# The last MLP of a four-layer decoder: sums that begin with x by token, and a final norm by tile of tokens

## The chip, the core and the metric

The kernel runs on one core of a Trainium2 chip. The metric is the time of one execution in device microseconds (us). Five engines work side by side and wait for each other by semaphores: TensorE (PE; its weight loads are shown apart as PEld), VectorE (DVE), ScalarE (ACT), GpSimd (POOL) and SyncE (SP), which issues nearly all DMAs here. PE writes its results into PSUM, eight banks of 128 partitions x 512 floats; all else lies in SBUF.

## What is computed

The input x has 256 tokens of 1024 features, in float32. Four layers follow; each adds a mixer's result and then an MLP's result to x, and a norm ends the program.

```python
def rmsnorm(x, gain):
    xf = x.astype(jnp.float32)
    y = xf * lax.rsqrt(jnp.mean(xf * xf, axis=-1, keepdims=True) + RMS_EPS)
    return (y * gain.astype(jnp.float32)).astype(x.dtype)

def sqrelu_mlp(h, w1, w2):
    a = jax.nn.relu(h @ w1)
    return (a * a) @ w2

    for i in range(DEPTH):
        h = rmsnorm(x, norm_mix[i])
        ...
        x = x + y.astype(x.dtype)
        x = x + sqrelu_mlp(rmsnorm(x, norm_mlp[i]), mlp_w1[i], mlp_w2[i]).astype(x.dtype)
    return rmsnorm(x, norm_final)
```

The mixers of layers 0 and 3 are gated linear attention with heads of 128, that of layer 1 is softmax attention, that of layer 2 a pooling over windows. The change concerns the end of the mixer of layer 3, the MLP of layer 3 and the final norm.

## The kernel before

**Layout.** x lives in SBUF as `xT` (L173): features on partitions, 8 blocks of 128 features, 256 tokens along the row. The second tile of 128 tokens is kept in reversed order (`token_order`, L72), which a mixer needs. `x_tok` and `y_tok` (L255, L256) are by token: tokens on partitions.

**Precision.** Each weight block is loaded as float32 (`raw`), rounded by ACT to `whi` (L974) and its rest taken by DVE as `wlo` (L1318); activations are split in the same way (`xh`, `xl`, L987 and L1329). A product is three matmuls: high by high, low by high, high by low.

**The MLP.** `mlp_up` (L566) computes a block of 512 hidden features, features on partitions, into the bank pairs `hb` and `misc`; `hidden` on ACT (L1256) and DVE (L1727) applies the norm's root, relu and the square. `mlp_down` (L596) multiplies these 512 features by 512 rows of the second weight and adds into four banks `acc[2c + t]`, by token: c is the half of the 1024 features, t the tile of tokens. The first call clears the banks (`first=True`), the others add to them for the eight blocks of the hidden layer. The last call signals `acc_ready` per bank, in the order acc[0] to acc[3].

**Order on PE at the MLP's start** (L928 to L938): the first `mlp_up`, then `ones_mm` (the sum of squares over features by a product with ones, into acc[3]), the second `mlp_up`, the first `mlp_down`, then a loop in which up and down alternate. Each engine has its own written-out order; nothing is reordered.

**Way back to features.** ACT copies the four sums to `y_tok` (L1302). PE transposes them back (`back_transposes`, L618): eight 128x128 blocks for the half c = 0 between the third and the last quarter of the last `mlp_down`, and eight for c = 1 at the end. DVE adds the transposed blocks to xT (`mlp_out`, L1775). In the mixer, DVE's `mixed` (L1696) makes the like addition for the attention's result.

**The end.** For the final norm DVE multiplies xT by the gains (`gained`, L1781), ACT squares xT (L993), PE sums the squares with ones (L948) into one bank, ACT takes Ln and Exp(-0.5 x) of 256 columns (`rms`, L1000 and L1002), DVE multiplies by the root and puts the second tile's tokens back in order (L1794), PE transposes 16 blocks to tokens (L956), DVE copies the four banks to `x_tok` (L1799), and SP stores each tile of 128 x 1024 floats (L454).

**The start.** SP loads x and five sets of gain rows (L381 to L386); PE transposes the rows to columns (L632) when all five are there, and DVE copies them to `gains` (L1349).

## Time and profile before

| what | value |
|---|---|
| time, median of 3 runs (lowest to highest) | 1246.8 us (1245.49 to 1247.59) |
| time of the profiled execution | 1245.68 us |
| span of the profiled execution, first to last instruction | 1243.4 us |
| instructions | 17205 |
| HBM read, written | 200.52 MB, 1.06 MB (162 GB/s over the span) |
| mean granted clock of TensorE | 0.988 of full speed |

The profiled execution's time is 2.28 us longer than its span. A row of a timeline gives the start, the duration, the engine, the line, the operation with its output and inputs, the shape, and in brackets the idle time ahead of it with what ended it. Consecutive instructions of one line are merged ("x8"); the duration is then that from the first start to the last end. Matmuls are pipelined, so that of two that follow each other the second starts before the first has ended: what one costs on PE is the step from start to start. A float32 product is two records on PE, a transpose one, a product of the split weights one.

### The profile page before, as it was taken

What the parts mean: (1) busy time and instruction counts of PE and PEld (TensorE: products, weight loads), DVE (VectorE), ACT (ScalarE), POOL (GpSimd) and SP (SyncE); (2) the same over time, 40 slices, a digit from 0 to 9 for tenths busy, and PEclk for the clock granted to TensorE, in tenths of its full rate; (3) what the DMA queues carried; (4) which work ended last, traced back from release to release, by engine and by line L of the source; (5) the groups of instructions that cost most, each with busy time, mean ns of one, the idle gap of its engine ahead of it and who ended that gap; (6) DMA issues with size and microseconds to landing.
All of it is one profiled execution on the core that took longest, in us unless ns stands there. A gap on an engine that the chain in (4) does not pass through costs nothing.

```text
span 1243.4 us, 17205 instructions
## 1 busy us (share of the span) xinstructions
PE 1189.7 (96%) x6867; PEld 1040.1 (84%) x6867; DVE 798.5 (64%) x808; ACT 672.9 (54%) x787; POOL 47.8 (4%) x40
## 2 busy tenths in 40 slices
PE   6999899999999999999997999999989989999997
PEld 5999898888888989888886788888779988788885
DVE  6687756655656555755556776556777766755653
ACT  5955556545454444554445555545785575545451
POOL 4000000000001001000001100000100001000000
PEclk8999999999999999999998999999989999999999
DMA  9443235654455435545545456456433324564620
GB/s 344 152 136 102 82 122 169 204 201 172 166 206 203 137 105 191 182 166 202 202 132 191 172 187 224 160 202 203 134 104 111 120 76 136 190 216 166 220 87 34
DMA packets 84584, 202.38 MB, mean 163 GB/s; under 512 B 3253, under 2 KB 5383, under 8 KB 84272
## 3 DMA queue, kind: packets, MB, share of 16 engines
q1 hardware_dynamic: 84496, 201.58, 47.4%
q8 instruction: 40, 0.66, 0.2%
q14 instruction: 16, 0.13, 0.0%
q0 software_dynamic: 32, 0.02, 0.0%
HBM read 200.52 MB, written 1.06 MB: 162 GB/s over the span
## 4 chain that ended last, share of the span: by engine, by line
PE 77%; DVE 10%; ACT 7%; issue 4%; DMA 2%; POOL 0%; SPq 0%; DVEq 0%; ACTq 0%; POOLq 0%
PE misc L576 8%; PE acc L608 8%; PE hb L576 8%; PE acc L610 8%; PE acc L609 8%; PE misc L577 4%; PE hb L577 4%; DVE wlo L1318 4%; PE hb L517 3%; PE hb L519 3%; PE hb L520 3%; ACT whi L974 2%; PE acc L706 2%; PE hb L533 2%; PE hb L534 2%
## 5 line engine op out<-in xcount | busy, mean ns | idle before, releaser
L1318 DVE TENSOR_TENSOR wlo<-raw,whi 128x2048 fp32r<-128x2048 f32 x186 | 426.8, 2325 | 175.7 <-ACT whi L974 175.7
L974 ACT ACTIVATE whi<-raw 128x2048 fp32r<-128x2048 f32 x186 | 347.6, 1905 | 107.8 <-PE acc L610 91.6
L608 PE MATMUL acc<-whi,arena_r 128*128 128x512 f32 x512 | 200.5, 392 | 0.0
L610 PE MATMUL acc<-whi,arena_r 128*128 128x512 f32 x512 | 199.7, 390 | 0.0
L609 PE MATMUL acc<-wlo,arena_r 128*128 128x512 f32 x512 | 199.4, 390 | 0.0
L576 PE MATMUL hb<-xhl,whi 128*128 128x512 f32 x512 | 184.7, 402 | 5.2 <-DVE arena L1732 2.9
L576 PE MATMUL misc<-xhl,whi 128*128 128x512 f32 x512 | 182.7, 399 | 3.8 <-DVE xT L1716 3.6
L577 PE MATMUL hb<-xhl,wlo 128*128 128x256 f32 x512 | 144.1, 281 | 0.0
L577 PE MATMUL misc<-xhl,wlo 128*128 128x256 f32 x512 | 143.7, 281 | 0.0
L576 PEld LDWEIGHTS hb<-xhl,whi 128*128 128x128 f32 x512 | 96.9, 189 | 31.5 <-DVE arena L1732 4.0
L576 PEld LDWEIGHTS misc<-xhl,whi 128*128 128x128 f32 x512 | 96.2, 188 | 28.6 <-DVE xT L1716 4.2
L610 PEld LDWEIGHTS acc<-whi,arena_r 128*128 128x128 f32 x512 | 96.1, 188 | 20.8
L608 PEld LDWEIGHTS acc<-whi,arena_r 128*128 128x128 f32 x512 | 96.1, 188 | 20.8 <-DVE wlo L1318 0.5
L609 PEld LDWEIGHTS acc<-wlo,arena_r 128*128 128x128 f32 x512 | 96.2, 188 | 19.1
L517 PE MATMUL hb<-xhl,whi 128*128 128x256 f32 x352 | 102.5, 291 | 5.6 <-DVE wlo L1318 3.1
L520 PE MATMUL hb<-xhl,wlo 128*128 128x256 f32 x352 | 99.5, 283 | 0.0
L519 PE MATMUL hb<-xhl,whi 128*128 128x256 f32 x352 | 99.5, 283 | 0.0
L577 PEld LDWEIGHTS hb<-xhl,wlo 128*128 128x128 f32 x512 | 97.4, 190 | 0.9
L1269 ACT ACTIVATE arena<-arena 128x512 f32<-128x512 f32 x64 | 40.5, 632 | 106.1 <-DVE arena L1737 106.1
L577 PEld LDWEIGHTS misc<-xhl,wlo 128*128 128x128 f32 x512 | 96.7, 189 | 0.0
L1742 DVE TENSOR_TENSOR arena_r<-arena,arena_r 128x512 fp32r<-128x512 f32 x64 | 44.3, 693 | 78.0 <-ACT arena_r L1272 78.0
L517 PEld LDWEIGHTS hb<-xhl,whi 128*128 128x128 f32 x352 | 67.3, 191 | 7.3 <-DVE wlo L1318 3.7
(242 smaller groups left out, 1847.8 us busy)
## 6 DMA issues: line engine op xcount, KB each, us to landing
raw<-in_mlp_w_dram SPq DMA_DIRECT2D x128, 1024.0 KB, 5.4
raw<-in_a_w_in_dram SPq DMA_DIRECT2D x32, 1024.0 KB, 5.4
raw<-in_b_w_qkv_dram SPq DMA_DIRECT2D x12, 1024.0 KB, 7.2
raw<-in_a_w_out_dram SPq DMA_DIRECT2D x8, 1024.0 KB, 5.1
raw<-in_b_w_out_dram SPq DMA_DIRECT2D x4, 1024.0 KB, 5.1
arena<-in_x_dram SPq DMA_DIRECT2D x1, 1024.0 KB, 5.2
arena<-in_decay_dram SPq DMA_DIRECT2D x1, 1024.0 KB, 10.9
arena<-bias_rows SPq DMA_DIRECT2D x1, 1024.0 KB, 5.7
```

The lines of the kernel that those rows point to most:

```text
L517: pe.matmul(o, h, x_[0][:, kt, :], start=kt == 0 and half == 0, stop=False, skip_group_check=True)
L519: pe.matmul(o, h, x_[1][:, kt, :], start=False, stop=False, skip_group_check=True)
L520: mm = pe.matmul(o, l, x_[0][:, kt, :], start=False, stop=kt == KT - 1, skip_group_check=True)
L576: pe.matmul(o[:, :], h, xhl[:, kt, :, :], start=kt == 0, stop=False, skip_group_check=True)
L577: mm = pe.matmul(o[:, 0:SEQ], l, xh[:, kt, :], start=False, stop=kt == KT - 1, skip_group_check=True)
L608: pe.matmul(o, ys, h, start=first and kt == 0, stop=False, skip_group_check=True)
L609: pe.matmul(o, ys, l, start=False, stop=False, skip_group_check=True)
L610: mm = pe.matmul(o, yl, h, start=False, stop=last and kt == 3, skip_group_check=True)
L974: act.activation(whi[:, g % 2, u, 0:n], raw[:, g % 2, u, 0:n], ACT.Copy).then_inc(hi_done, 1)
L1269: act.activation(act_s[:, i, :], act_u[:, i, :], ACT.Square)
L1318: dve.tensor_tensor(wlo[:, g % 2, u, 0:n], raw[:, g % 2, u, 0:n], whi[:, g % 2, u, 0:n].bitcast(F32), ALU.subtract).then_inc(lo_done, 1)
L1742: dve.tensor_tensor(hl[:, par, 2 * i:2 * i + 2, :], act_s[:, i, :].rearrange("p (a b) -> p a b", a=2), hh[:, par, 2 * i:2 * i + 2, :].bitc ...
```

## The change

In the last layer only, x never goes back to features:

- DVE's `mixed` writes the mixer's sum to `x_plain` instead of xT, with the second tile's tokens back in order: two additions of 128x2x128 instead of one of 128x512. The MLP's norm, split and products then read `x_plain` (`x_of`).
- PE starts the four acc sums with x itself: `x_by_token` multiplies blocks of `x_plain` by the identity, 16 products of 128x128 in float32, 12 of them behind `ones_mm`, 4 (acc[3], which first holds the mean) ahead of the first `mlp_down`, which no longer clears the banks. The sums thus end as the final x, by token.
- ACT squares each bank with a sum along the row (`final_squares`), takes Ln and Exp of one column per tile (`final_norm`) and scales the first half of the features; DVE prepares the first half times the gain (`gained`) and makes the second half in one instruction.
- The final gain comes as a row broadcast to 128 partitions, by a load behind the last weight loads; its eight gain columns, and their load at the start, go.
- Each tile is stored as two halves of 128 x 512 floats.
- The back transposes of the last layer, the sum of squares on PE, the 16 transposes and the copies at the end are gone.

The numbering of the gain columns behind the removed eight shifts by 8 and is left out below.

```diff
         y_tok = carve(0, 4, CH)
-        x_gained = carve(4096, KT, SEQ)
+        x_plain = carve(4096, KT, SEQ)
+        final_gain = carve(6144, D)
+        gained = carve(7168, TT, CH)
+        final_sq = carve(8192, TT, CH)
+        final_sums, final_base, final_rstd = (arena[:, at:at + w] for at, w in ((9216, 4), (9220, 2), (9222, 2)))
         o_r_at = [hn_flat[:, 512 * p:512 * p + 512] for p in range(4)]
...
         out_banks = [hb[0], hb[1], misc[0], misc[1]]
+        def x_of(n):
+            return x_plain if n == 2 * DEPTH - 1 else xT
         up_pairs = [hb_pair, misc_pair]
...
-            if n == 2 * DEPTH:
-                return hb[0]
             return acc[3] if n % 2 else misc[0]
...
             sp.dma_start(gain_rows[32:64, :], norm_mlp.rearrange("l (f p) -> (l f) p", p=P)).then_inc(const_in, 16)
-            sp.dma_start(gain_rows[64:72, :], norm_final.rearrange("(f p) -> f p", p=P)).then_inc(const_in, 16)
-            sp.dma_start(gain_rows[72:80, :], c_scale.rearrange("l (f p) -> (l f) p", p=P)).then_inc(const_in, 16)
-            sp.dma_start(gain_rows[80:82, :], a_head_norm).then_inc(const_in, 16)
+            sp.dma_start(gain_rows[64:72, :], c_scale.rearrange("l (f p) -> (l f) p", p=P)).then_inc(const_in, 16)
+            sp.dma_start(gain_rows[72:74, :], a_head_norm).then_inc(const_in, 16)
...
                         .then_inc(inv_in, 16)
+                if layer == DEPTH - 1:
+                    sp.wait_ge(x_ready, 4 * (2 * layer + 2))
+                    sp.dma_start(final_gain, norm_final.rearrange("(a d) -> a d", a=1).to_broadcast([P, D]))\
+                        .then_inc(final_gain_in, 16)
             for t in range(TT):
-                sp.wait_ge(out_sb, 2 * (t + 1))
-                sp.dma_start(out[0, t * P:(t + 1) * P, :], x_tok[:, t, :]).then_inc(out_dma, 16)
-            sp.wait_ge(out_dma, 16 * TT)
+                for c, there in ((0, out_half_sb), (1, out_rest_sb)):
+                    cs = slice(c * CH, (c + 1) * CH)
+                    sp.wait_ge(there, t + 1)
+                    sp.dma_start(out[0, t * P:(t + 1) * P, cs], x_tok[:, t, cs]).then_inc(out_dma, 16)
+            sp.wait_ge(out_dma, 16 * 2 * TT)
...
                             mm.then_inc(acc_ready, 1)
-                            if c == 1 and t == 0:
+                            if c == 1 and t == 0 and layer < DEPTH - 1:
                                 back_transposes(layer, 0)
                 if not last:
                     mm.then_inc(down_done, 1)
+            def x_by_token(c, t):
+                for f in range(4):
+                    pe.matmul(acc[2 * c + t][:, f * P:(f + 1) * P], x_plain[:, 4 * c + f, t * P:(t + 1) * P], ident[:, :],
+                              start=f == 0, stop=False, skip_group_check=True)
...
                 ones_mm(n + 1)
+                if layer == DEPTH - 1:
+                    for c, t in ((0, 0), (0, 1), (1, 0)):
+                        x_by_token(c, t)
                 mlp_up(layer, g + 1, 2 * (g + 1), hl0 + 2)
-                mlp_down(layer, g + 2, 0, 2 * (g + 2), hl0, first=True)
+                if layer == DEPTH - 1:
+                    pe.wait_ge(rstd_ready, n + 2)
+                    x_by_token(1, 1)
+                mlp_down(layer, g + 2, 0, 2 * (g + 2), hl0, first=layer < DEPTH - 1)
                 with pe.Fori(0, (NCH - 2) // 2) as it:
...
                 mlp_down(layer, g + 2 * NCH - 1, 1, 2 * (g + 2 * NCH - 1), hl0 + 2 * NCH - 2, last=True)
-                if layer == DEPTH - 1:
-                    back_transposes(layer, 1)
-            n = 2 * DEPTH
-            for f in range(KT):
-                pe.wait_ge(sq_ready, 2 * n + f // 4 + 1)
-                if f == 0:
-                    pe.wait_ge(rstd_ready, n)
-                mm = pe.matmul(hb[0][:, 0:SEQ], ones[:, :], hn[:, f, :], start=f == 0, stop=f == KT - 1)
-            mm.then_inc(ms_mm, 1)
-            for t in range(TT):
-                for c in range(2):
-                    for f in range(4 * c, 4 * c + 4):
-                        pe.wait_ge(hn_done, 2 * t + c + 1)
-                        mm = pe.transpose(acc[2 * t + c][:, f % 4 * P:(f % 4 + 1) * P],
-                                          hn[:, f, t * P:(t + 1) * P], ident[:, :])
-                    mm.then_inc(out_mm, 1)
...
+                src = x_of(n)
                 for f in range(KT):
                     act.wait_ge(x_ready, 4 * n + f // 2 + 1)
-                    if n < 2 * DEPTH:
-                        if f == 0 and n == 0:
-                            act.wait_ge(gains_sb, 1)
-                        act.activation(xh[:, f, :], xT[:, f, :], ACT.Copy, scale=gains[:, gain_col(n, f):gain_col(n, f) + 1])\
-                            .then_inc(xh_done, 1)
+                    if f == 0 and n == 0:
+                        act.wait_ge(gains_sb, 1)
+                    act.activation(xh[:, f, :], src[:, f, :], ACT.Copy, scale=gains[:, gain_col(n, f):gain_col(n, f) + 1])\
+                        .then_inc(xh_done, 1)
                     if f in between:
...
                         fs = slice(f - 3, f + 1)
-                        act.activation(hn[:, fs, :], xT[:, fs, :], ACT.Square).then_inc(sq_ready, 1)
+                        act.activation(hn[:, fs, :], src[:, fs, :], ACT.Square).then_inc(sq_ready, 1)
...
-                for i in range(3):
-                    y_copy(i)
-                take_x(n + 2, {1: lambda: y_copy(3)})
-            rms(2 * DEPTH)
+                if layer < DEPTH - 1:
+                    for i in range(3):
+                        y_copy(i)
+                    take_x(n + 2, {1: lambda: y_copy(3)})
+            def final_squares(i):
+                act.wait_ge(acc_ready, 4 * (DEPTH - 1) + i + 1)
+                act.activation(final_sq[:, i % 2, :], acc[i][:, :], ACT.Square, accum_out=final_sums[:, i:i + 1])\
+                    .then_inc(sums_done, 1)
+            def final_norm(t):
+                own = slice(t, t + 1)
+                act.wait_ge(base_done, t + 1)
+                act.wait_ge(sums_done, 3 + t)
+                ch.did(act.activation(final_rstd[:, own], final_sums[:, 2 + t:3 + t], ACT.Ln, scale=1.0 / D,
+                                      bias=final_base[:, own]))
+                ch.settle()
+                act.activation(final_rstd[:, own], final_rstd[:, own], ACT.Exp, scale=-0.5).then_inc(final_rstd_done, 1)
+                act.wait_ge(final_rstd_done, t + 1)
+                act.wait_ge(gained_done, t + 1)
+                act.activation(x_tok[:, t, 0:CH], gained[:, t, :], ACT.Copy, scale=final_rstd[:, own])\
+                    .then_inc(out_half_sb, 1)
+            final_squares(0)
+            final_squares(1)
+            act.wait_ge(sums_done, 2)
+            final_squares(2)
+            final_norm(0)
+            final_squares(3)
+            final_norm(1)
...
                             ins = dve.scalar_tensor_tensor(out=xT[:, f, :], in0=z[:, i, :],
-                                                           scalar=gains[:, 72 + f:73 + f], in1=xT[:, f, :],
+                                                           scalar=gains[:, 64 + f:65 + f], in1=xT[:, f, :],
                                                            op0=ALU.mult, op1=ALU.add)
                             ch.did(ins, x_ready if i else None)
                     else:
-                        ob = out_banks[k]
-                        ch.did(dve.tensor_tensor(xT[:, pair, :], ob[:, :].rearrange("p (a b) -> p a b", a=2),
-                                                 xT[:, pair, :], ALU.add), x_ready)
+                        ob = out_banks[k][:, :].rearrange("p (a b) -> p a b", a=2)
+                        if layer == DEPTH - 1:
+                            own = slice(SEQ - 1, P - 1, -1)
+                            ch.did(dve.tensor_tensor(x_plain[:, pair, 0:P], ob[:, :, 0:P], xT[:, pair, 0:P], ALU.add))
+                            ch.did(dve.tensor_tensor(x_plain[:, pair, P:SEQ], ob[:, :, own], xT[:, pair, own], ALU.add),
+                                   x_ready)
+                        else:
+                            ch.did(dve.tensor_tensor(xT[:, pair, :], ob, xT[:, pair, :], ALU.add), x_ready)
                     ch.settle()
...
-                def gained(k):
-                    for f in (2 * k, 2 * k + 1):
-                        col = gain_col(2 * DEPTH, f)
-                        ch.did(dve.tensor_scalar(x_gained[:, f, :], xT[:, f, :], gains[:, col:col + 1], None, ALU.mult))
-                take_x(n + 2, mlp_out, {k: lambda k=k: gained(k) for k in range(4)} if layer == DEPTH - 1 else {})
-            dve.wait_ge(rstd_ready, 2 * DEPTH + 1)
-            ch.settle()
-            for t, own in ((0, slice(0, P)), (1, slice(SEQ - 1, P - 1, -1))):
-                for c in range(2):
-                    fs = slice(4 * c, 4 * c + 4)
-                    r = rstd[:, own].rearrange("p (a b) -> p a b", a=1).to_broadcast([P, 4, P])
-                    ch.did(dve.tensor_tensor(hn[:, fs, t * P:(t + 1) * P], x_gained[:, fs, own], r, ALU.mult), hn_done)
+                if layer < DEPTH - 1:
+                    take_x(n + 2, mlp_out)
+            dve.wait_ge(final_gain_in, 16)
             for t in range(TT):
-                for c in range(2):
-                    dve.wait_ge(out_mm, 2 * t + c + 1)
-                    ch.did(dve.tensor_copy(x_tok[:, t, c * CH:(c + 1) * CH], acc[2 * t + c][:, :]), out_sb)
+                own = slice(t, t + 1)
+                dve.wait_ge(sums_done, t + 1)
+                ch.did(dve.tensor_scalar(final_base[:, own], final_sums[:, own], 1.0 / D, EPS, ALU.mult, ALU.add), base_done)
+                ch.did(dve.tensor_tensor(gained[:, t, :], acc[t][:, :], final_gain[:, 0:CH], ALU.mult), gained_done)
+            for t in range(TT):
+                dve.wait_ge(final_rstd_done, t + 1)
+                ch.did(dve.scalar_tensor_tensor(out=x_tok[:, t, CH:D], in0=acc[2 + t][:, :], scalar=final_rstd[:, t:t + 1],
+                                                in1=final_gain[:, CH:D], op0=ALU.mult, op1=ALU.mult), out_rest_sb)
...
```

What the change moves on an engine, at three places. PE at the start of the last MLP, before and now (`hb` and `misc` are the banks of the up projection, `acc` those of the sums; L466 and L478 are `ones_mm`, L633 is `x_by_token`, the rest belongs to `mlp_up`):

```order
L576 MATMUL misc<-xhl,whi 128x512
L577 MATMUL misc<-xhl,wlo 128x256
L466 MATMUL acc<-hn,ones 128x256 x2
L576 MATMUL hb<-xhl,whi 128x512
L577 MATMUL hb<-xhl,wlo 128x256
```

```order
L588 MATMUL misc<-xhl,whi 128x512
L589 MATMUL misc<-xhl,wlo 128x256
L478 MATMUL acc<-hn,ones 128x256 x2
L633 MATMUL acc<-ident,arena 128x128 x12
L588 MATMUL hb<-xhl,whi 128x512
L589 MATMUL hb<-xhl,wlo 128x256
```

Twelve products stand between the mean and the second up projection; the other four stand between that and the first down projection.

DVE from the mixer's last additions to the MLP's first, in layer 3, before and now (L1716, now L1749 and L1750, is `mixed`; L1318, now L1349, the weights' split; L1329, now L1360, the split of x):

```order
L1716 TENSOR_TENSOR xT<-hb,xT 128x512 x2
L1329 SCALAR_TENSOR_TENSOR xhl<-xT,gains,xhl 128x256 x4
L1318 TENSOR_TENSOR wlo<-raw,whi 128x2048
L1716 TENSOR_TENSOR xT<-misc,xT 128x512
L1318 TENSOR_TENSOR wlo<-raw,whi 128x2048
L1716 TENSOR_TENSOR xT<-misc,xT 128x512
L1329 SCALAR_TENSOR_TENSOR xhl<-xT,gains,xhl 128x256 x4
```

```order
L1349 TENSOR_TENSOR wlo<-raw,whi 128x2048
L1749 TENSOR_TENSOR arena<-misc,xT 128x2x128
L1750 TENSOR_TENSOR arena<-misc,xT 128x2x128
L1349 TENSOR_TENSOR wlo<-raw,whi 128x2048
L1749 TENSOR_TENSOR arena<-misc,xT 128x2x128
L1750 TENSOR_TENSOR arena<-misc,xT 128x2x128
L1360 SCALAR_TENSOR_TENSOR xhl<-arena,gains,xhl 128x256 x4
```

Each addition has become two; the splits stand where they stood.

ACT behind the last loop, to its end, before and now (L1302 is the copy of a sum; L1316 is `final_squares`, L1323 to L1329 `final_norm`; `arena` holds all the small tiles):

```order
L1302 ACTIVATE arena<-acc0 128x512
L1302 ACTIVATE arena<-acc1 128x512
L1302 ACTIVATE arena<-acc2 128x512
L1302 ACTIVATE arena<-acc3 128x512
L993 ACTIVATE hn<-xT 128x1024 x2
L1000 ACTIVATE rstd<-hb,eps_col 128x256
L1002 ACTIVATE rstd<-rstd 128x256
```

```order
L1316 ACTIVATE arena<-acc2 128x512
L1323 ACTIVATE arena<-arena 128x1
L1326 ACTIVATE arena<-arena 128x1
L1329 ACTIVATE arena<-arena 128x512
L1316 ACTIVATE arena<-acc3 128x512
L1323 ACTIVATE arena<-arena 128x1
L1326 ACTIVATE arena<-arena 128x1
L1329 ACTIVATE arena<-arena 128x512
```

The squares of acc[0] and acc[1] stand ahead of these rows. The norm of tile 0 lies before the squares of acc[3], and behind these only two one-column instructions and one scaling follow.

## Rows read from the trace of the kernel before

**Rows 1.** The page's part 1: engine, busy us (share of the span), instructions.
```profile
PE 1189.7 (96%) x6867; PEld 1040.1 (84%) x6867; DVE 798.5 (64%) x808; ACT 672.9 (54%) x787; POOL 47.8 (4%) x40
```

**Rows 2.** Busy time by window: us, busy (instructions) by engine, clock, DMA.
```profile
1060.00:1227.00 167.00, 167.00 (x838) 141.20 (x839) 97.01 (x81) 80.08 (x78) 0.00 (x0) 1.00 0.46 162
```

**Rows 3.** The chain of waits, its end: start us, us, what.
```profile
1227.79 0.61 ACT arena L1302
...
1234.39 0.48 ACT rstd L1000
1234.89 0.43 ACT rstd L1002
1235.35 2.49 DVE hn L1794 x4
...
1239.63 0.60 DVE arena L1799
```

**Rows 4.** Timeline of the start: start us, us, engine, line, operation, [idle, releaser].
```profile
2.20 0.37 SPq L384 DMA_DIRECT2D arena<-in_norm_final_dram  x1
...
7.01 0.37 PE L632 MATMUL misc<-ident,arena 82*128 82x82 f32 x1 [7.01 <-DMA arena<-in_a_head_norm_dram]
...
8.34 0.42 DVE L1355 COPY xT<-acc 128x256 f32<-128x256 f32 x1 [0.60 <-PE acc L636]
8.68 0.41 DVE L1356 COPY xT<-acc 128x256 f32<-128x256 f32 x1
...
15.71 0.77 PE L532 MATMUL acc<-whi,xhl 128*128 128x512 f32 x1 [4.92 <-DVE wlo L1318]
```

**Rows 5.** Timeline of DVE, last layer, before its MLP.
```profile
1043.86 0.68 DVE L1716 TENSOR_TENSOR xT<-misc,xT 128x512 f32<-128x512 f32 x1
1047.40 2.29 DVE L1318 TENSOR_TENSOR wlo<-raw,whi 128x2048 fp32r<-128x2048 f32 x1 [2.85 <-ACT whi L974]
1049.61 0.69 DVE L1716 TENSOR_TENSOR xT<-misc,xT 128x512 f32<-128x512 f32 x1
```

**Rows 6.** Timeline of PE, start of the last MLP.
```profile
1050.35 0.49 PE L576 MATMUL misc<-xhl,whi 128*128 128x512 f32 x1 [1.79 <-DVE xT L1716]
...
1057.39 1.02 PE L466 MATMUL acc<-hn,ones 128*128 128x256 f32 x4
1059.96 0.50 PE L576 MATMUL hb<-xhl,whi 128*128 128x512 f32 x1 [1.54 <-DVE arena L1732]
```

**Rows 7.** Timeline of PE, f32 products of the last mixer.
```profile
991.91 1.95 PE L717 MATMUL acc<-arena 128*128 128x128 f32 x16
993.62 0.36 PE L517 MATMUL hb<-xhl,whi 128*128 128x256 f32 x1
```

**Rows 8.** Timeline of PE, ahead of the last quarter of the down projection.
```profile
1223.64 0.40 PE L610 MATMUL acc<-whi,arena_r 128*128 128x512 f32 x1
...
1223.87 1.04 PE L625 MATMUL hb<-ident,arena 128*128 128x128 f32 x8
...
1224.67 0.47 PE L608 MATMUL acc<-whi,arena_r 128*128 128x512 f32 x1
```

**Rows 9.** Groups of ACT by shape: names, shapes, count, busy us, mean ns.
```profile
L1143 ACT ACTIVATE hn<-hn 128x512 f32<-128x512 f32 x8 | 5.1, 632 | 0.3
...
L1217 ACT ACTIVATION_READ_ACCUMULATOR arena<-acc,small 128x1 f32 x16 | 3.1, 196 | 0.0
```

**Rows 10.** The stores, by their tile: durations ns, first and last start us.
```profile
L454 SPq DMA_DIRECT2D out_dram<-arena x2: 351/354/357, 1239.1 to 1240.3; - x2
...
DMA to landing us min/median/max: 2.7/2.7/2.7
```

**Rows 11.** DMA issues: queue, count, KB each, median us to landing.
```profile
arena<-in_inv_dram SPq DMA_DIRECT2D x1, 512.0 KB, 4.5
...
bias_rows<-arena POOLq DMA_DIRECT2D x1, 16.0 KB, 1.9
```

**Rows 12.** Timeline of SyncE's queue, the last weight loads.
```profile
1190.20 2.58 SPq L395 DMA_DIRECT2D raw<-in_mlp_w_dram  x2
```

More of the change, by code:

```diff
@@ L179, in build_decoder @@
         ones = sb("ones", [P, P])
-        gains = sb("gains", [P, 82])
+        gains = sb("gains", [P, 74])
         decay = sb("decay", [P, 16, P], F32R)
@@ L248, in build_decoder @@
         bias_row = arena[0:HEADS, 12288:12800]
-        gain_rows = arena[0:82, 12288:12288 + P]
+        gain_rows = arena[0:74, 12288:12288 + P]
         bucket = arena[0:BUCKETS + 1, 4096:4608]
@@ L303, in build_decoder @@
         band_loaded, yh_done, yl_done, pool_mm = sem("band_loaded"), sem("yh_done"), sem("yl_done"), sem("pool_mm")
-        out_mm, out_sb, out_dma = sem("out_mm"), sem("out_sb"), sem("out_dma")
+        x_sums, final_gain_in, sums_done, base_done, final_rstd_done, gained_done, out_half_sb, out_rest_sb, out_dma = (
+            sem("x_sums"), sem("final_gain_in"), sem("sums_done"), sem("base_done"), sem("final_rstd_done"),
+            sem("gained_done"), sem("out_half_sb"), sem("out_rest_sb"), sem("out_dma"))
         block = ctx.enter_context(nc.Block())
@@ L318, in gain_col @@
         def gain_col(n, f):
-            if n == 2 * DEPTH:
-                return 64 + f
             return (0 if n % 2 == 0 else 32) + 8 * (n // 2) + f
@@ L630, in _ @@
             pe.wait_ge(pool_const, 2)
-            pe.wait_ge(const_in, 16 * 5)
-            pe.transpose(misc[1][:, 0:82], gain_rows, ident[0:82, 0:82]).then_inc(gains_T, 1)
+            pe.wait_ge(const_in, 16 * 4)
+            pe.transpose(misc[1][:, 0:74], gain_rows, ident[0:74, 0:74]).then_inc(gains_T, 1)
             pe.wait_ge(x_in, 16)
@@ L1328, in lo @@
                     dve.wait_ge(xh_done, 8 * n + f + 1)
-                    ch.did(dve.scalar_tensor_tensor(out=xl[:, f, :], in0=xT[:, f, :],
+                    ch.did(dve.scalar_tensor_tensor(out=xl[:, f, :], in0=x_of(n)[:, f, :],
                                                     scalar=gains[:, gain_col(n, f):gain_col(n, f) + 1],
@@ L1335, in take_x @@
                     update(k)
-                    if n < 2 * DEPTH and k % 2:
+                    if k % 2:
                         for f in range(2 * k - 2, 2 * k + 2):
@@ L1348, in _ @@
             dve.wait_ge(gains_T, 1)
-            ch.did(dve.tensor_copy(gains[:, :], misc[1][:, 0:82]), gains_sb)
+            ch.did(dve.tensor_copy(gains[:, :], misc[1][:, 0:74]), gains_sb)
             ch.settle()
@@ L1571, in o_norm @@
                         ch.settle()
-                        ch.did(dve.scalar_tensor_tensor(out=gz[p], in0=r, scalar=gains[:, 80 + j:81 + j], in1=gz[p],
+                        ch.did(dve.scalar_tensor_tensor(out=gz[p], in0=r, scalar=gains[:, 72 + j:73 + j], in1=gz[p],
                                                         op0=ALU.mult, op1=ALU.mult), on_done)
```

1 line of the change is left out of this document (removed).

## The prediction

> **What bounds the kernel now.** I read the page's shares first, then the last multilayer stage in one window, then the end of the chain of waits, and last the stretches that the diff touches, engine by engine. TensorE (PE) is busy for 96% of the span [rows 1]. Between 1060 and 1227 us, which is nearly all of the last MLP, it is busy without a gap, at a granted clock of 1.00 (the 2.4 GHz level), while VectorE (DVE) has 97 of 167 us and ScalarE (ACT) 80 [rows 2]. So in this stretch each microsecond that PE gains or loses moves the end by as much. Behind it PE is no longer the bound: from ACT's read of the last sum at 1227.79 the chain goes by turns through ACT, PE and DVE (way back to features, squares, mean, root, scaling, way back to tokens, copies) until DVE's last copy at 1239.63 and its store [rows 3]. From 1227.79 to the end of the span are 1243.4 - 1227.79 = 15.61 us. That is the stretch that the change rewrites; what it pays with lies on PE at the start of the same MLP.
>
> **Part by part.** The sum is made against the profiled execution: span 1243.4, time 1245.68 us.
>
> *Start.* PE's first instruction waits until 7.01 for the last of five loads of gain rows. One of them, which SyncE issued in 0.37 us, goes, and the ones behind it move up [rows 4]. Gain between 0 (the landing was set by the megabyte of x ahead of it) and 0.4; I take 0.2, since nothing tells the two apart. All that leads to PE's first weight matmul, which waits for DVE at 15.71, hangs on it, so I let it stand to the end.
>
> *x in plain order.* In the last layer each of four DVE additions becomes two of half the width. A pair of copies of that width from PSUM, the second read backwards, takes from 8.34 to 9.09, 0.75 us [rows 4], where the addition takes 0.69 [rows 5]: +0.06 each. The first two additions have slack ahead of what follows. The last two stand in series: the addition at 1043.86 releases ACT, whose split releases DVE's split at 1047.40, behind which the addition at 1049.61 waits in line [rows 5], and PE waits for that one until 1050.35 [rows 6]. So +0.12; bounds 0 and, with nothing of a pair overlapping (2 x 0.42 - 0.69 = 0.15 each), 0.3.
>
> *x by token on PE, twelve products.* The nearest row has the same shape and type, a 128x128 f32 weight against 128 f32 columns: 8 such products are 16 records, from 991.91 to the next start at 993.62, so 0.107 us a record [rows 7]. Twelve products are 24 records, 2.57 us. They come where PE now waits: the four records of the mean begin at 1057.39 and last 1.02, the next could enter some 0.2 before their end, at 1058.2, and the next one starts only at 1059.96, on DVE's sum of the first half tile [rows 6]. The gap of 1.76 covers that much; 0.81 is left on the path. Bounds: 0.55 (the queue entered still earlier) and 1.02 (only the idle 1.54 of the row covers). If DVE's sum came earlier the cover would go, and all 2.57 would count.
>
> *The last four products.* They stand before the first down projection, where PE has no gap [rows 2]: 8 x 0.107 = 0.86, and 0.08 for the change between kinds of matmul (0.47 against 0.39 in the row after transposes [rows 8]): +0.94, bounds 0.86 and 1.1. Their wait for the root of the mean is long over, ACT has it ten microseconds before.
>
> A transpose of the same block is one record where this product is two: the 8 transposes at 1223.87 fill the place of 8 records [rows 8]. The Trainium skill, "Perfetto Trace Analysis", section Optimizing Tensor Performance, asks that a logical transpose be a transpose and not a standard matmul, which speaks against these sixteen; the trace agrees on the price. By that rule's form they would be 16 x 0.11 = 1.7 us shorter and the sum below would be 1.7 lower; as the kernel stands, the two-record price counts.
>
> *Taken out of the middle.* The 8 transposes ahead of the last quarter go: from 1223.64 to 1224.67 is 1.03 us where an ordinary step is 0.23, and the next matmul takes 0.08 longer [rows 8]: -0.88. DVE's and ACT's work for that half went on beside PE and frees nothing.
>
> *The tail.* Let T be ACT's start on the last sum. Square takes 0.60 like the copy in its place [rows 3], and the read of its accumulator 0.20, overlapping by 0.1 [rows 9]: T+0.70, with a hand-over T+0.75. Ln and Exp now work on one column, which the trace doesn't show. Above they are bounded by the rows for 256 columns (0.48 and 0.43 [rows 3]), below by the accumulator's read of one column (0.196 [rows 9]). 512 columns take 0.632 [rows 9], 256 take 0.43, so 0.2 belongs to the columns: I take 0.28 and 0.22, next to the lower bound, and have both by T+1.30. ACT scales its half from SBUF (0.63 [rows 9]) until T+1.95, DVE its half (0.7) until about T+2.05. SyncE issues the first half store at T+2.0 and the second an issue step later, about T+2.45. Now the last issue begins at 1240.3 [rows 10] and the span ends 3.1 later, at 1243.4. A store of 512 KB lands in 2.7 [rows 10], one of 16 KB in 1.9 on another queue [rows 11]; for 256 KB I take the middle, 2.3, and keep both ends. So the end is T + 2.45 + 3.1 - 0.4, about T + 5.2, instead of T + 15.6: -10.4; bounds -9.6 (2.7, Ln and Exp as for 256 columns) and -10.9 (1.9, one-column price). Tile 0 is done 2.7 us earlier with its bank and hides. The gain vector's load stands behind the last weight loads, at 1193 [rows 12], and a load of the same 512 KB lands in 4.5 [rows 11], 20 us ahead of its use.
>
> The Trainium skill, "DMA: Bandwidth & Descriptors", Anatomy of one DMA and Rules for kernel authors, gives a DMA 2.0 us plus its bytes at 436 GB/s and advises to coalesce small transfers. That estimate is 3.2 us for the 512 KB store, which this trace shows landing in 2.7, so the measurement decides; for 256 KB it is 2.6, and the sum would be 0.3 higher.
>
> **Sum.** -0.2 + 0.12 + 0.81 + 0.94 - 0.88 - 10.4 = -9.6; best ends -10.8, worst -8.1. From the profiled 1245.68 that gives 1236.1; from the median of the three runs, 1246.8, it gives 1237.2. The profiled run is 1.1 under that median and inside the runs' spread (1245.49 to 1247.59), so I predict halfway: 1236.6 us.
>
> **Rivals.**
> 1. *No cover for the twelve products* (DVE's sum is not what PE waits for once the order changes, or PE takes the products late). For it: the gap was read from one wait. Against: the mean's four records are already placed there. All 2.57 count: 1236.6 + 1.76 = 1238.4. Chance 0.10.
> 2. *Half stores land no sooner*, and the second queues behind the first, for half the transfer again (2.7 / 2 = 1.35 at most, 0.4 for the landing): up to 1236.6 + 1.75 = 1238.3. For it: the two are issued within half a microsecond. Against: today's two stores are issued 1.2 us apart and both land in 2.7 [rows 10], so the first doesn't keep the second back. Chance 0.10. The skill's advice above to coalesce points this way.
> 3. *The gain vector is late.* DVE's first instruction of the tail waits for it, and behind that stand both bases and the gained halves, so also ACT's Ln. From its landing the tail takes some 6.8 us (DVE 1.75, ACT's square, Ln, Exp and copy of tile 1 about 1.8, the store 3.2). Up to a landing at 1221 it costs nothing; from about 1239 on the kernel is slower than before, by 1 us for each: 1250 at a landing of 1241. For it: the load is a broadcast of one row to all partitions and stands last in SyncE's queue. Against: a load that size takes 4.5 us [rows 11], and this one would need 46. Chance 0.04, half of it past the point.
>
> **How the numbers follow.** Forecast 0.76, rivals 0.10, 0.10 and 0.04. The range takes the bounds of the sum from either base (1245.5 - 10.8 = 1234.7, 1247.6 - 8.1 = 1239.5), rivals 1 and 2, which lie inside, and half a microsecond on each side for terms that can add up: 1234.2 to 1240.2. A measurement of this kernel can tell about 0.2%, 2.5 us, from no change. Forecast and rivals 1 and 2 are faster by more: 0.96; rival 3 splits into 0.02 and 0.02.
>
> **What would show it.** In the changed profile: PE's first instruction before 7.0; a block of 24 f32 records of about 2.6 us behind the mean with no wait after it, and one of 8 records before the first down projection; the last four groups of the down projection without a break; from ACT's last Square to the end of the span about 5.2 us, with Ln and Exp under 0.3 each and two half stores issued half a microsecond apart. It is wrong if PE shows a wait inside the last MLP, if a one-column Ln costs as much as 256 columns, if the last store is issued later than 2.7 us after that Square, or if DVE's tail begins by waiting for a DMA.

## The result and the profile after

The changed kernel takes 1242.6 us (median; 1240.9 to 1243.86), the one before 1246.8 (1245.44 to 1247.59): a ratio of 0.9965, 95% interval 0.9955 to 0.9974. The predicted 1236.6 and its range, up to 1240.2, are missed by 6.0 and 2.4 us. The profiled execution has a span of 1240.5 us against 1243.4: 2.9 us went, where the sum was 9.6.

Nearly every term of the sum is found in the changed trace at its size. The start, PE's first row in the timeline (columns: start us, duration us, engine, line, operation, operands, what ended the idle time before it):

```profile
6.62 0.36 PE L650 MATMUL misc<-ident,arena 74*128 74x74 f32 x1 [6.62 <-DMA arena<-in_a_head_norm_dram]
```

It was 7.01 [rows 4]: 0.39 gained, where 0.2 was taken (the other traces of the kernel before, in the runs below, begin at 6.70 to 7.00, so 0.1 to 0.4). The last of the split additions, in DVE's timeline of the last layer, and PE's row behind it:

```profile
1054.12 0.42 DVE L1749 TENSOR_TENSOR arena<-misc,xT 128x256 f32<-128x256 f32 x1
1054.45 0.41 DVE L1750 TENSOR_TENSOR arena<-misc,xT 128x256 f32<-128x256 f32 x1
```

```profile
1054.93 0.50 PE L588 MATMUL misc<-xhl,whi 128*128 128x512 f32 x1 [1.98 <-DVE arena L1750]
...
1062.09 1.02 PE L478 MATMUL acc<-hn,ones 128*128 128x256 f32 x4
1062.95 2.84 PE L633 MATMUL acc<-ident,arena 128*128 128x128 f32 x24
1065.55 0.48 PE L588 MATMUL hb<-xhl,whi 128*128 128x512 f32 x1
...
1076.93 1.05 PE L633 MATMUL acc<-ident,arena 128*128 128x128 f32 x8
1077.74 0.48 PE L620 MATMUL acc<-whi,arena_r 128*128 128x512 f32 x1
1078.06 0.40 PE L621 MATMUL acc<-wlo,arena_r 128*128 128x512 f32 x1
```

A pair takes 0.33 + 0.41 = 0.74 where one addition took 0.69 [rows 5], as forecast; PE's wait behind the last pair is 1.98 where it was 1.79 [rows 6]: +0.19, forecast +0.12. From the mean's first record to the next projection's first matmul are now 1065.55 - 1062.09 = 3.46 us, before 1059.96 - 1057.39 = 2.57 [rows 6]: +0.89, forecast +0.81, and no wait stands behind the 24 records. The last four products take 0.81 and the next step 0.32 in place of 0.24: +0.89, forecast +0.94. The tail, in ACT's, DVE's and SyncE's timelines:

```profile
1235.31 0.60 ACT L1316 ACTIVATE arena<-acc 128x512 f32<-128x512 f32 x1 [0.66 <-PE acc L622]
1235.80 0.19 ACT L1316 ACTIVATION_READ_ACCUMULATOR arena<-acc 128x1 f32 x1
1236.09 0.30 ACT L1323 ACTIVATE arena<-arena 128x1 f32<-128x1 f32 x1
1236.41 0.20 ACT L1326 ACTIVATE arena<-arena 128x1 f32<-128x1 f32 x1
1236.65 0.72 ACT L1329 ACTIVATE arena<-arena 128x512 f32<-128x512 f32 x1
```

```profile
1236.65 0.75 DVE L1828 SCALAR_TENSOR_TENSOR arena<-acc,arena 128x512 f32<-128x512 f32 x1 [1.98 <-ACT arena L1326]
```

```profile
1234.67 3.54 SPq L466 DMA_DIRECT2D out_dram<-arena  x4
```

From the last Square at 1235.31 to the end of the span at 1240.5 are 5.19 us; forecast 5.2, before 15.6.

What the sum doesn't hold is in the middle of every layer. In a window of the last MLP in which PE is busy without a gap at a granted clock of 1.00, it starts fewer instructions (columns: window, its length, busy time and count of PE, PEld, DVE, ACT and POOL, granted clock, DMA share, GB/s). Before, then after:

```profile
1100.00:1200.00 100.00, 100.00 (x506) 84.69 (x505) 59.99 (x44) 48.37 (x44) 0.00 (x0) 1.00 0.54 189
```

```profile
1100.00:1200.00 100.00, 100.00 (x494) 83.34 (x493) 58.70 (x45) 48.69 (x45) 0.00 (x0) 1.00 0.49 171
```

A row's duration doesn't show this (0.39 in both), since matmuls overlap; the distance between starts does. Here are, of PE's timeline, the first matmul of a down stretch (48 of them, no wait inside), the first of the up stretch behind it (64), and the first of the next down stretch; before, then after:

```profile
1093.60 0.40 PE L608 MATMUL acc<-whi,arena_r 128*128 128x512 f32 x1
...
1104.54 0.39 PE L576 MATMUL hb<-xhl,whi 128*128 128x512 f32 x1
...
1115.83 0.40 PE L608 MATMUL acc<-whi,arena_r 128*128 128x512 f32 x1
```

```profile
1100.32 0.39 PE L620 MATMUL acc<-whi,arena_r 128*128 128x512 f32 x1
...
1111.51 0.39 PE L588 MATMUL hb<-xhl,whi 128*128 128x512 f32 x1
...
1122.80 0.39 PE L620 MATMUL acc<-whi,arena_r 128*128 128x512 f32 x1
```

Down took 10.94 us and takes 11.19; up takes 11.29 in both. There are 8 down stretches in each of 4 layers. At 0.25 each, 32 of them would lose 8.0 us; added up over the two traces they lose 7.5, as a few at a layer's beginning or end differ by less (the first of the second layer even went from 11.45 to 11.25). All of this is lost on matmuls that the diff doesn't touch. Counted so, the forecast terms as measured give -0.39 + 0.19 + 0.89 + 0.89 - 0.88 - 10.42 = -9.7 (the -0.88 is the forecast's own; -0.92 is read at run 1 below) and this +7.5, together -2.2; the spans differ by -2.9. One stretch makes up the 0.7 between: the third up stretch of the first MLP takes 12.02 before and 11.29 now (below, at the second run). Smaller differences of both signs are left out of this account.

### The profile page after: what moved, and what is told of

Read it like the earlier page. It is cut to its first block, busy times and chain, and to the rows that moved or that the text cites. A ratio compares the mean times of both kernels' runs of the same rounds, so it can differ in the third digit from the quotient of the medians.

```text
span 1240.5 us, 17170 instructions
## 1 busy us (share of the span) xinstructions
PE 1191.4 (96%) x6851; PEld 1037.3 (84%) x6851; DVE 792.3 (64%) x798; ACT 672.6 (54%) x793; POOL 47.7 (4%) x40
## 4 chain that ended last, share of the span: by engine, by line
PE 80%; DVE 8%; ACT 6%; issue 3%; DMA 2%; POOL 0%; SPq 0%; ACTq 0%; DVEq 0%; POOLq 0%
PE acc L621 9%; PE acc L620 9%; PE acc L622 9%; PE misc L588 9%; PE hb L588 9%; PE misc L589 4%; PE hb L589 4%; PE hb L529 3%; PE hb L531 3%; PE hb L532 3%; DVE wlo L1349 3%; PE acc L724 2%; ACT whi L979 2%; PE hb L544 2%; PE hb L546 2%
## 5 line engine op out<-in xcount | busy, mean ns | idle before, releaser
L1349 DVE TENSOR_TENSOR wlo<-raw,whi 128x2048 fp32r<-128x2048 f32 x186 | 427.0, 2325 | 184.8 <-ACT whi L979 184.7
L620 PE MATMUL acc<-whi,arena_r 128*128 128x512 f32 x512 | 202.6, 396 | 0.0
L621 PE MATMUL acc<-wlo,arena_r 128*128 128x512 f32 x512 | 202.3, 395 | 0.0
L622 PE MATMUL acc<-whi,arena_r 128*128 128x512 f32 x512 | 202.1, 395 | 0.0
L529 PE MATMUL hb<-xhl,whi 128*128 128x256 f32 x352 | 103.8, 295 | 4.4 <-DVE arena L1693 2.3
L531 PE MATMUL hb<-xhl,whi 128*128 128x256 f32 x352 | 100.7, 286 | 0.0
```

The costliest lines, as they stand in the source:

```text
L529: pe.matmul(o, h, x_[0][:, kt, :], start=kt == 0 and half == 0, stop=False, skip_group_check=True)
L531: pe.matmul(o, h, x_[1][:, kt, :], start=False, stop=False, skip_group_check=True)
L620: pe.matmul(o, ys, h, start=first and kt == 0, stop=False, skip_group_check=True)
L621: pe.matmul(o, ys, l, start=False, stop=False, skip_group_check=True)
L622: mm = pe.matmul(o, yl, h, start=False, stop=last and kt == 3, skip_group_check=True)
L1349: dve.tensor_tensor(wlo[:, g % 2, u, 0:n], raw[:, g % 2, u, 0:n], whi[:, g % 2, u, 0:n].bitcast(F32), ALU.subtract).then_inc(lo_done, 1)
```

## The experiments

The suspicion came from the kernel's tiles. `gains` shrank from 82 to 74 columns. Tiles are placed one behind the other at multiples of 32 bytes, so it takes 320 bytes of each partition instead of 352, and all tiles behind it, arena_r the last, begin 32 bytes lower. By the sizes of the tiles between them, arena_r began 162,560 bytes behind whi before, which is 635 x 256. arena_r holds hh and hl, the stationary operand of the down projection; its moving operand, whi and wlo, stands ahead of `gains` and did not move, nor did any operand of the up projection. Times below are medians of 5 executions, of 11 in runs 3 and 6; ratios are to the kernel before, measured beside each group of runs at 1246.4 to 1246.7 us, with 95% intervals.

**1. The changed kernel, tiles where they were.**

```diff
-        gains = sb("gains", [P, 74])
+        gains = sb("gains", [P, 82])
...
-            ch.did(dve.tensor_copy(gains[:, :], misc[1][:, 0:74]), gains_sb)
+            ch.did(dve.tensor_copy(gains[:, 0:74], misc[1][:, 0:74]), gains_sb)
```

> The changed kernel with its tile of gain columns left at 82 columns (8 unused), so that every tile behind it stands at the address that it had before the change. Theory (the down projection is slower because its stationary operand, hh and hl in arena_r, moved down by 32 bytes): a down stretch of 48 matmuls takes 10.94 us again instead of 11.19, over 32 stretches 7.9 us, so the time falls from 1242.6 to about 1235, between 1234 and 1238. Rival (something else in the change slows the down projection, as the changed order of DMAs, the new tiles of the tail or the waits): nothing moves, 1242.6 within 1.5, and a down stretch of 11.19.

Measured: 1235.86 us, ratio 0.9923 (0.9909 to 0.9937), span 1233.7, and in its timeline of PE

```profile
1095.34 0.40 PE L620 MATMUL acc<-whi,arena_r 128*128 128x512 f32 x1
...
1106.29 0.39 PE L588 MATMUL hb<-xhl,whi 128*128 128x512 f32 x1
```

a down stretch of 10.95. The place of the tiles is the cause, and nothing else in the change. Without it the change brings 1243.4 - 1233.7 = 9.7 us between profiles, where the sum was 9.6. That they meet within 0.1 is in part luck: the spans of run 1's five executions go from 1232.9 to 1235.9, between the medians, 1246.37 and 1235.86, it is 10.5, and 0.7 of the 9.7 is the third up stretch named above, which the sum doesn't hold. For the *middle*, from the first to the last matmul of the last two down stretches are 21.60 us, before, with the transposes between, 22.52: -0.92.

**2 to 4. How far, and which tile.** The kernel before with 8 and with 16 unused columns more in `gains` (90 and 98 columns: all behind it 32 and 64 bytes higher), and the changed kernel with a gap ahead of arena_r alone, which is the edit shown:

```diff
+        sb("gap", [P, 8])
         arena_r = sb("arena_r", [P, 4096], F32R)
```

> The kernel before, with 8 unused columns more in its tile of gain columns, so that every tile behind it moves up by 32 bytes and nothing else changes. Theory (a start of arena_r that is no multiple of 64 bytes costs): a down stretch takes 11.19 us instead of 10.94, and the time rises from 1246.8 to 1254.7, between 1252.5 and 1256.5. Rival (the cause is another part of the change): 1246.8 within 1.5, and 10.94.

> The kernel before, with 16 unused columns more in its tile of gain columns: every tile behind it moves up by 64 bytes. Theory (what counts is whether the start is a multiple of 64 bytes): 1246.8 within 1.5, and a down stretch of 10.94 us. Rival (any move of the tiles against each other or against the tiles that stay costs, whatever its size): slower as with 32 bytes, about 1254.

> The changed kernel with a gap of 32 bytes ahead of arena_r alone: arena_r starts at a multiple of 64 bytes again, while the tiles between the gain columns and it (decay, masks and the large arena among them) stay 32 bytes off. Theory (it is arena_r, where PE's stationary operand of the down projection lies): a down stretch of 10.94 us, and about 1235, between 1234 and 1238. Rival (the place of another tile counts, as the large arena that PSUM is read into): 1242.6 within 1.5, and 11.19.

Measured: 1251.62 (1.0042, 1.0029 to 1.0056) with a down stretch of 11.19; 1248.03 (1.0015, 1.0006 to 1.0024) with 11.20; 1235.93 (0.9923, 0.9909 to 0.9936) with 10.94. The cause works on the kernel before alone, and arena_r is the tile. Its run, the fourth, in PE's timeline:

```profile
1094.89 0.40 PE L621 MATMUL acc<-whi,arena_r 128*128 128x512 f32 x1
...
1105.83 0.39 PE L589 MATMUL hb<-xhl,whi 128*128 128x512 f32 x1
```

The second run came 3 us under its expectation though its stretch was as expected. All 32 down stretches lose 7.5 here too, not 8.0, which is 0.5 of it. The granted clock in the beginning of the first MLP looks like another part, before and with the 32 bytes:

```profile
181.00:196.00 15.00, 13.22 (x67) 11.12 (x66) 10.09 (x10) 8.77 (x9) 3.89 (x3) 0.89 0.47 144
```

```profile
181.00:196.00 15.00, 12.60 (x69) 10.46 (x68) 10.09 (x9) 9.12 (x10) 3.61 (x3) 1.00 0.47 148
```

The same 64 matmuls take 14.95 and 13.42 us. But these 1.5 us don't reach the end: PE, when it is earlier, waits for DVE, and the next up stretch begins at nearly the same time. Before, then with the 32 bytes:

```profile
197.13 0.50 PE L576 MATMUL hb<-xhl,whi 128*128 128x512 f32 x1
```

```profile
196.87 0.50 PE L576 MATMUL hb<-xhl,whi 128*128 128x512 f32 x1 [1.39 <-DVE arena L1732]
```

What is left stands in the stretch after that: the third up stretch takes 12.02 before, with a wait of 0.53 for DVE's wlo in it, and 11.29 with the 32 bytes, without a wait. In all fourteen profiles the two go together: where the window from 181 to 196 has a granted clock of 0.89 (before, runs 3, 4 and 9) the third up stretch takes 12.02 to 12.19, elsewhere 11.10 to 11.53. So some 0.7 goes with the clock; how often it falls there single profiles can't say, and the rest of the 3 us stays unexplained. In the third run my theory of multiples of 64 bytes fell, and the time hid it: down is as slow as with 32, but up is faster, 11.10:

```profile
1095.08 0.39 PE L608 MATMUL acc<-whi,arena_r 128*128 128x512 f32 x1
...
1106.28 0.40 PE L576 MATMUL hb<-xhl,whi 128*128 128x512 f32 x1
...
1117.38 0.39 PE L608 MATMUL acc<-whi,arena_r 128*128 128x512 f32 x1
```

No operand of up had moved. The faster pace occurs in the kernel before too: one of its up stretches, from 723.18, takes 11.15, where 22 take 11.29.

**5 to 7. The place itself, or the place against the weights.** The kernel before with `gains` of 114 columns (all behind it 128 bytes higher); with a gap of 64 bytes ahead of whi (weights and all behind them 64 higher); and with that gap and another 64 bytes behind wlo (weights 64 higher, the rest 128), which is the edit shown:

```diff
+        sb("gap", [P, 16])
         whi = sb("whi", [P, 2, 2, 2048], F32R)
         wlo = sb("wlo", [P, 2, 2, 2048], F32R)
+        sb("gap_2", [P, 16])
         xT = sb("xT", [P, KT, SEQ])
```

> The kernel before, with 32 unused columns more in its tile of gain columns: every tile behind it moves up by 128 bytes. At 32 and 64 bytes the down stretch took 11.19 and 11.20 us. Theory (the start of arena_r counts by multiples of 128 bytes): 10.94 us again, and 1246.4 within 1.5. Rival (any move against the tiles that stay, the weights' among them, costs): 11.19, and slower by 2 to 6 us as with 32 and 64 bytes.

> The kernel before, with 64 unused bytes ahead of the split weights (whi, wlo): they and every tile behind them, xhl and arena_r among them, move up by 64 bytes, so all operands of PE's matmuls keep their places against each other. Theory (the stationary operand's own start counts): a down stretch of 11.20 us as with arena_r alone 64 bytes off, and, as the up projection's stationary operand (the weights) is now off too, its stretch of 64 matmuls rises above 11.29, by up to 0.0053 for each, 0.34. Rival (the operands' places against each other count): 10.94 and 11.29, and 1246.4 within 1.5.

> The kernel before, with 64 unused bytes ahead of the split weights and 64 behind them: whi and wlo move up by 64 bytes, all behind them by 128. In the down projection they are the moving operand, in the up projection the stationary one. Theory (the stationary operand's own start counts): down 10.94 us, up above 11.29 by up to 0.34. Rival (places against each other): down 11.20, as the weights stand 64 bytes off against arena_r, and up above 11.29 too, as they do against xhl.

Measured: 1251.48 (1.004, 1.0027 to 1.0054), down 11.15; 1246.38 (0.9999, 0.999 to 1.0008), down 10.92; 1252.6 (1.0044, 1.003 to 1.0057), down 11.20. The second and the third, in PE's timeline:

```profile
1093.57 0.39 PE L609 MATMUL acc<-whi,arena_r 128*128 128x512 f32 x1
...
1104.49 0.39 PE L577 MATMUL hb<-xhl,whi 128*128 128x512 f32 x1
```

```profile
1098.18 0.41 PE L610 MATMUL acc<-whi,arena_r 128*128 128x512 f32 x1
...
1109.38 0.40 PE L578 MATMUL hb<-xhl,whi 128*128 128x512 f32 x1
```

The theory fell in all three. arena_r 64 bytes higher costs when the weights stay (third run) and nothing when they go with it (sixth). What counts is the distance between the two operands of the down projection. Up is a miss of its own: in the sixth run it is mostly at 11.29, as the rival had it, but in the seventh, where theory and rival both had it above 11.29, it alternates between 11.30 and 11.17. raw, which stayed, and xhl, which in the seventh run kept its distance to arena_r, are not the partner; the weights are.

**8. x by token earlier**, on run 1 (whose edit is left out here and below), in PE's wait ahead of the first up projection's last quarter:

```diff
+                            if half == 0 and f == 3 and layer == DEPTH - 1:
+                                x_by_token(0, 0)
+                                x_by_token(0, 1)
...
-                    for c, t in ((0, 0), (0, 1), (1, 0)):
-                        x_by_token(c, t)
+                    x_by_token(1, 0)
```

> The changed kernel with 82 gain columns, and PE's x by token for the first two sums moved into its wait ahead of the last quarter of the first up projection's first half (1.98 us at 1050.45); only the third sum's stay behind the mean. Theory: 16 records of 0.107, 1.7 us, vanish in that wait, the third's 0.86 vanish in the 1.76 behind the mean, so the 0.84 of today's 2.60 that no wait covers goes: from 1235.9 to about 1235.1, between 1234 and 1236.5. Rival (PE takes them late, or the clock's level in that stretch falls or rises with the wait filled): the wait stays over 1 us, or the stretch from 1048 to 1063 gains or loses more than 1 us.

```profile
1047.59 1.95 PE L636 MATMUL acc<-ident,arena 128*128 128x128 f32 x16
1049.73 0.50 PE L588 MATMUL misc<-xhl,whi 128*128 128x512 f32 x1 [0.20 <-DVE arena L1752]
...
1057.76 1.05 PE L636 MATMUL acc<-ident,arena 128*128 128x128 f32 x8
1059.33 0.50 PE L588 MATMUL hb<-xhl,whi 128*128 128x512 f32 x1 [0.51 <-DVE arena L1770]
```

The wait of 1.98 falls to 0.20, and from there to the next projection's first matmul are 9.60 us instead of 10.63 (1050.45 to 1061.08 in run 1): 1.0 gained on the path. The time, 1236.03 (0.9916, 0.9903 to 0.993), can't tell that from run 1.

**9 and 10. By what multiple, and does up follow the same rule.** On run 1, 64 floats behind wlo (xhl and arena_r 256 bytes higher against the weights); and 32 floats there with 96 ahead of arena_r (xhl 128, arena_r 512 higher), which is the edit shown:

```diff
+        sb("gap", [P, 32])
         xT = sb("xT", [P, KT, SEQ])
...
+        sb("gap_2", [P, 96])
         arena_r = sb("arena_r", [P, 4096], F32R)
```

> The changed kernel with 82 gain columns, and 256 unused bytes behind the split weights: xhl (the up projection's moving operand) and arena_r (the down projection's stationary one) move up by 256 bytes against the weights. The stretches so far were at arena_r's place of before (10.94 us), -32 (11.19), +32 (11.19), +64 (11.20) and +128 bytes (11.15). Theory A (places against each other count by multiples of 256): down 10.94 us, time 1235.9 within 1.5. Theory B (only multiples of 512, the spacing of the operands' blocks): down about 11.2, and some 7.5 us longer, 1243. The up stretch, of which arena_r is no part: 11.29 where the place of xhl against the weights doesn't matter by 256, about 11.10 (and some 4 us less) or 11.6 where it does.

> The changed kernel with 82 gain columns, 128 unused bytes behind the split weights and 384 ahead of arena_r: against the weights, xhl moves up by 128 bytes and arena_r by 512. Down: 10.94 us, by either theory of the run with 256. Up, if the operands' places matter there as they do in the down projection and the present place is the good one: 11.29 rises by 0.2 to 0.3 for a stretch, 5 to 8 us in all, about 1242; if they don't, 11.29 and 1235.9 within 1.5.

Measured: 1237.08 (0.9924, 0.991 to 0.9937), down 10.95 and up 11.28; 1233.69 (0.9903, 0.989 to 0.9917), down 10.88 and up 11.22. The ninth, then the tenth:

```profile
1096.89 0.40 PE L621 MATMUL acc<-whi,arena_r 128*128 128x512 f32 x1
...
1107.84 0.39 PE L589 MATMUL hb<-xhl,whi 128*128 128x512 f32 x1
```

```profile
1093.10 0.39 PE L622 MATMUL acc<-whi,arena_r 128*128 128x512 f32 x1
...
1103.98 0.40 PE L590 MATMUL hb<-xhl,whi 128*128 128x512 f32 x1
...
1115.20 0.39 PE L622 MATMUL acc<-whi,arena_r 128*128 128x512 f32 x1
```

Theory A holds: 0, 256 and 512 bytes are fast, -32, 32, 64 and 128 slow. Up doesn't follow: with its moving operand 128 bytes off against the weights it was a little faster, not slower. Whether that place or another tile's did it is not shown, nor why down is 10.88 here and not 10.94. The tenth run is the fastest kernel here, 32 x 0.07 of down and about as much of up under run 1 in the stretches (3.0 us in the spans of the two profiles); its interval overlaps that of run 1.

**11 and 12. Two terms of the sum by themselves**, on run 1: one whole store for each tile, and all sixteen products ahead of the down projection.

```diff
-                for c, there in ((0, out_half_sb), (1, out_rest_sb)):
...
+                sp.wait_ge(out_half_sb, t + 1)
+                sp.wait_ge(out_rest_sb, t + 1)
+                sp.dma_start(out[0, t * P:(t + 1) * P, :], x_tok[:, t, :]).then_inc(out_dma, 16)
...
```

```diff
-                if layer == DEPTH - 1:
-                    for c, t in ((0, 0), (0, 1), (1, 0)):
-                        x_by_token(c, t)
...
-                    x_by_token(1, 1)
+                    for c, t in ((0, 0), (0, 1), (1, 0), (1, 1)):
+                        x_by_token(c, t)
```

> The changed kernel with 82 gain columns, and one store of 512 KB a tile of tokens again, issued when both halves are there, in place of two of 256 KB. Theory (the prediction's term: a half store lands in 2.3 where a whole one took 2.7): 0.4 us longer, 1236.3, which the times can't tell from 1235.9, and in the trace the last store lands 2.6 to 2.8 after its issue instead of 2.0 to 2.3. Rival (two half stores hold each other up): shorter by up to 1.3.

> The changed kernel with 82 gain columns, and all sixteen products of x by token ahead of the first down projection, none behind the mean. Theory (the prediction's cover: 1.76 us of the twelve hide behind PE's wait for DVE's first sum): that wait comes back with 1.5 to 1.8, the block of 32 records ahead of the down projection takes 3.4 where the 8 take 0.81, and the time rises by 1.7, to about 1237.6. Rival (no cover: PE would not have waited): no wait comes back, and the time stays at 1235.9 within 0.5.

With whole stores, 1235.77 (0.9917, 0.9903 to 0.993), the trace has

```profile
1230.70 0.60 ACT L1315 ACTIVATE arena<-acc 128x512 f32<-128x512 f32 x1 [0.59 <-PE acc L621]
```

```profile
out_dram<-arena SPq DMA_DIRECT2D x2, 512.0 KB, 2.6
```

and ends at 1235.9: 5.2 us from the last Square, as with halves (1228.53 to 1233.7 in run 1). The half store lands in 2.2 instead of 2.6, but is issued one step later; the halves bring nothing, and neither do they cost. The expectation, 0.4 longer with whole stores, missed for having left out that step. With the products late, 1237.99 (0.993, 0.9917 to 0.9944), 2.1 over run 1 in the median (the intervals overlap), the wait is back:

```profile
1061.88 0.50 PE L588 MATMUL hb<-xhl,whi 128*128 128x512 f32 x1 [1.40 <-DVE arena L1766]
1073.09 3.73 PE L633 MATMUL acc<-ident,arena 128*128 128x128 f32 x32
1076.57 0.48 PE L620 MATMUL acc<-whi,arena_r 128*128 128x512 f32 x1
```

The cover was real, at 1.4 rather than 1.5 to 1.8, and the block takes 3.48.

## Why the prediction missed

- **The step that failed** is *Start*. It counted what goes with the eight gain columns as one load, and let the tile's size pass. The tile is 32 bytes shorter on each partition; that moved arena_r against the weights and cost 0.25 us in most of 32 down stretches, 7.5 in all. The term holds this cost at nothing, without a reason. Run 1 undoes that alone and gives 6.7 us back, to 1235.86, which lies inside the range.
- The sentence that each microsecond of PE moves the end by as much held, and is why the loss came through in full. But the list of parts named only what the diff touches; a price for work that it doesn't touch was in no term, no rival and no bound, nor among the signs of being wrong.
- *x in plain order*, *twelve products*, *last four* and *middle* came within 0.1 of their terms, and the gain of *Start* itself within its bounds. Rival 1 (no cover) is out by run 12.
- *The tail* came to 5.19 against 5.2. One of its parts was mis-sized: ACT's copy takes 0.72, not 0.63, and smaller differences in the other parts make up for it. The 0.4 for the half store is there (the span ends 2.7 after the last issue at 1237.8, where it was 3.1), but so is the issue step of 0.45 that the same sum adds for the second half; the two cancel, and run 11 shows that halves are worth nothing. Rival 2 (half stores land no sooner, up to 1.75 more) is out: they land sooner, and cost nothing. The fit of the Trainium skill that the prediction sets beside them, "DMA: Bandwidth & Descriptors", Anatomy of one DMA, is given there for DMAs issued by GpSimd; these stores are SyncE's, and landed in 2.6 where it gives 3.2 and in 2.0 to 2.3 where it gives 2.6.
- *Rival 3* (gain vector late) is out: its load lands 6.6 us after its issue at 1200.54, not 4.5, still 20 us ahead of its first use at 1227.78. (By its own tail of 6.8 us a landing from about 1237 on would have made the kernel slower than before, not from 1239.)
- The range's upper end is a slip: 1239.5 and half a microsecond are 1240.0, not 1240.2. The result lies beyond both.

That the distance of arena_r to the weights decides, and by multiples of 256 bytes at the sizes tried, is shown. It sits in the step of PE itself and not in a contest with another engine: at the end of the last down stretch DVE, ACT, POOL and the DMAs do nothing, and the step stays slow. The changed kernel, its window and its first and last matmul there, then run 1's window:

```profile
1222.50:1226.90 4.40, 4.40 (x20) 3.56 (x19) 0.00 (x0) 0.00 (x0) 0.00 (x0) 1.00 0.00 0
```

```profile
1222.52 0.39 PE L620 MATMUL acc<-whi,arena_r 128*128 128x512 f32 x1
...
1226.71 0.39 PE L620 MATMUL acc<-whi,arena_r 128*128 128x512 f32 x1
```

```profile
1216.30:1220.35 4.05, 4.05 (x19) 3.37 (x18) 0.00 (x0) 0.00 (x0) 0.00 (x0) 1.00 0.00 0
```

These are 18 steps of 0.233 in the changed kernel; in run 1 there are 17 steps from 1216.32 to 1220.17, 0.226 each. What in PE makes the distance count was not tried and stays open.

## What to carry to other kernels

When a change alters a tile's size, look at the start of every tile behind it, and compare the distance between starts of matmuls that the change doesn't touch; durations and busy shares don't show it. Where PE is the bound, choose the distance between its two operands on purpose: an unused gap of 32 bytes, which made it a multiple of 256 again, was worth more here than half of the whole change. And a time that comes out "about the same" (run 3) can be two effects of opposite sign, which only the stretches tell.

## What was not expected of the hardware

The mean step of a 128x512 matmul in a down stretch was 0.2267 to 0.2281 us (10.88 to 10.95 / 48) with the two operands a multiple of 256 bytes from the distance of before (itself a multiple of 256), and 0.2323 to 0.2333 (11.15 to 11.20 / 48) otherwise. The mean step of up was 0.1734 to 0.1766 (11.10 to 11.30 / 64), and no rule for it came out of these runs: in run 3 it changed though no operand of up had moved. The Trainium skill, "SBUF — State Buffer", section Who interferes with whom, gives PE two read ports, one for the moving operand and one for the weight load, independent of each other. Taken by itself, that would have the places of the two operands against each other change nothing; runs 3 and 6, in which arena_r stands at the same address and the weights' place differs by 64 bytes, show 11.20 and 10.92, so here the measurement decides.
